# Two row tiles of a head pair in one attention step, with shared logits banks

**Profiler page.** One profiled execution on the slowest core, in us unless ns is written; L12 is line 12 of the kernel. 1 busy time (PEld: TensorE's weight loads), 2 busy tenths in 40 slices (PEclk: granted clock), 3 DMA queues, 4 the chain that ended last, 5 costly groups with the idle time before them and its releaser, 6 DMA issues.

```text
span 1567.7 us, 20230 instructions
## 1 busy us (share of the span) xinstructions
PE 1439.9 (92%) x8408; PEld 1011.8 (65%) x8408; DVE 785.8 (50%) x1518; ACT 314.1 (20%) x664; POOL 11.8 (1%) x21
## 2 busy tenths in 40 slices
PE   9999999999999999999999999999999577567577
PEld 6798898999445998898998446755544233233132
DVE  4888567756666977668656656535321000000001
ACT  3235430122002226330221002335400000000000
POOL 0000000000000000000000001000000000000000
PEclk9999999999999999999999999999999788788799
DMA  9574334444553534344444457556899999999998
GB/s 341 178 266 161 108 108 161 161 162 162 188 187 102 188 109 161 108 161 160 163 162 162 163 192 215 161 215 219 315 379 426 427 428 427 427 427 428 426 419 317
DMA packets 113916, 379.14 MB, mean 242 GB/s; under 512 B 10504, under 2 KB 22920, under 8 KB 103168
## 3 DMA queue, kind: packets, MB, share of 16 engines
q1 hardware_dynamic: 111952, 369.55, 61.9%
q0 software_dynamic: 1872, 8.27, 1.7%
HBM read 376.18 MB, written 5.72 MB: 244 GB/s over the span
## 4 chain that ended last, share of the span: by engine, by line
PE 79%; DMA 18%; SPq 2%; DVE 0%; issue 0%; ACT 0%; DVEq 0%
DMA ring<-in_w 17%; PE bank L1567 13%; PE bank L1620 12%; PE bank L1393 9%; PE bank L1194 7%; PE bank L1201 6%; PE bank L1317 4%; PE bank L1770 4%; PE bank L1365 3%; PE bank L1341 2%; PE bank L1669 2%; PE bank L1540 1%; PE bank L1542 1%; SPq L979 1%; PE bank L1267 1%; DMA hT<-in_w 1%
## 5 line engine op out<-in xcount | busy, mean ns | idle before, releaser
L1770 PE MATMUL bank<-ring,region 128*32 128x512 f32 x208 | 115.2, 717 | 50.7 <-DMA region<-in_w 50.7
L1770 PE MATMUL bank<-region 128*32 128x512 f32 x512 | 115.4, 721 | 47.0 <-DMA ring<-in_w 47.0
L1620 PE MATMUL bank<-region 128*128 128x512 f32 x320 | 140.6, 592 | 0.0
L1194 PE MATMUL bank<-hT,ring 128*128 128x256 f32 x512 | 114.8, 380 | 0.0
L1620 PEld LDWEIGHTS bank<-region 128*128 128x128 f32 x320 | 60.5, 190 | 74.6 <-issue 74.6
L1194 PEld LDWEIGHTS bank<-hT,ring 128*128 128x128 f32 x512 | 95.6, 190 | 12.9 <-issue 0.3
L1567 PE MATMUL bank<-region 128*128 128x128 f32 x768 | 100.5, 275 | 0.0
L1567 PEld LDWEIGHTS bank<-region 128*128 128x128 f32 x768 | 93.0, 192 | 0.0
L1770 PEld LDWEIGHTS bank<-region 128*32 128x32 f32 x512 | 28.8, 130 | 90.4 <-issue 90.4
L1770 PEld LDWEIGHTS bank<-ring,region 128*32 128x32 f32 x208 | 25.6, 129 | 86.4 <-issue 86.4
L3047 DVE TENSOR_TENSOR region<-bank,region 128x512 f32<-128x512 f32 x8 | 5.5, 692 | 135.0 <-ACT region L2188 135.0
(11 more groups left out here) (501 smaller groups left out, 2621.4 us busy)
## 6 DMA issues: line engine op xcount, KB each, us to landing
region<-in_w SPq DMA_DIRECT2D x43, 2048.0 KB, 38.6
ring<-in_w SPq DMA_DIRECT2D x30, 2048.0 KB, 37.9
ring<-in_w_in SPq DMA_DIRECT2D x26, 2048.0 KB, 8.2
ring<-in_w_up SPq DMA_DIRECT2D x16, 2048.0 KB, 8.0
ring<-in_w_down SPq DMA_DIRECT2D x32, 1024.0 KB, 6.3
own_slot<-in_w SPq DMA_DIRECT2D x7, 2048.0 KB, 43.8
ring<-in_w_out SPq DMA_DIRECT2D x6, 2048.0 KB, 8.0
region<-in_w SPq DMA_DIRECT2D x22, 512.0 KB, 9.4
```

Of the source, the lines that this page charges most:

```text
L1194: t = mm(b[:, 0:T], w[:, k, :], act[:, k, :], start=(k == 0), stop=(k == KD - 1))
L1620: t = mm(b[:, :], left[:, t2, :], right[:, t2, :], start=(c4 == 0 and t2 == 0), stop=(c4 == 7 and t2 == 1))
L1770: t = mm(b[32 * e:32 * e + 32, :], xg[:, k, 32 * e:32 * e + 32], four[e][c][:, 512 * (k % 2):512 * (k % 2) + 512], start=(k == 0), stop=(k ...
```

**Starting point.**

| | before |
|---|---|
| median of 3 runs | 1570.65 us (1568.99 to 1571.13) |
| profiled execution, its own time | 1569.52 us |
| its span in the profile | 1567.7 us |
| PE (TensorE) busy | 1439.9 us, 92% |
| PE weight loads busy | 1011.8 us, 65% |
| DVE (VectorE) busy | 785.8 us, 50% |
| ACT (ScalarE) busy | 314.1 us, 20% |
| DMA | 379.14 MB, mean 242 GB/s |
| chain that ended last | PE 79%, DMA 18%, SyncE's queue 2% |

**Task.**

```python
score = where(s_pos <= t_pos, score, NEG)              # indexer
top_score, top_idx = lax.top_k(score, k_top)           # 64 of up to 256 keys
logits = einsum('bqhd,bqkd->bhqk', q, k[top_idx]) * D ** -0.5
p = softmax(where(valid, logits, NEG))
out = einsum('bhqk,bqkd->bqhd', p, v[top_idx])
```

```python
p = softmax(q @ k_window * scale + rpb)                # neighbourhood, 8 heads
p_m = softmax(q @ k_mem * scale)                       # memory, 4 heads
x = x + concatenate([out_na, out_dil, out_mem]) @ w_out
x = x + hierarchical_moe(rms_norm(x))
```

**Change tried.** Neighbourhood, memory and selected-key attention take a head pair's two row tiles as one unit: both tiles' logits of a head lie in one bank, and the turned probabilities of a head lie in one bank, so a unit takes two banks at `dl` and two at `dt`. Softmax statistics stay one for each head and tile, so VectorE and ScalarE still run one instruction of 128 or 256 columns for each. The values' product takes both tiles' rows in one instruction. Dilated attention (units 0 to 3 of the second block) keeps its form. The second block goes from 16 units to 10, a layer from 6 to 3, and the step lists are written anew. The core of the diff:

```diff
-DIL_UNITS, NA_UNITS = 4, 12
+DIL_UNITS, NA_UNITS, UNITS = 4, 8, 10
 # block2_steps
-    s += turns(0, 1) + [p1[3], ("sg", 5)] + p2[:2] + turns(2, 3) + p2[2:3] + turns(10, 11) + p2[3:] + [("tb",)]
-    s += unit(4) + unit(5)       # unit(u): dl u, dn u-1, dt u-2, dp u-3
-    fill = {6: w(0, 0, 4), 7: w(0, 1, 4), 8: w(0, 0, 5), 9: w(0, 1, 5)}
-    for k in range(4):
-        fill[10 + 2 * k], fill[11 + 2 * k] = w(0, 0, k), w(0, 1, k)
-    for u in range(6, 19):
-        four = unit(u)
-        s += four[:1] + fill.get(u, []) + four[1:]
-    s += w(0, 0, 6) + w(0, 1, 6) + w(1, 0, 4, 5, 0, 1) + w(0, 0, 7) + w(0, 1, 7) + w(1, 0, 2, 3, 6, 7)
+    s += turns(0, 1) + [p1[3], ("sg", 5)] + p2[:2] + turns(2, 3) + p2[2:3] + turns(10, 11) + [("tb",), ("dl", 4)] + p2[3:]
+    s += [("dn", 4)] + w(0, 0, 4) + w(0, 1, 4) + [("dl", 5)] + w(0, 0, 5) + [("dt", 4)]
+    fill = [w(0, 1, 5) + w(0, 0, 0), w(0, 1, 0) + w(0, 0, 1), w(0, 1, 1) + w(0, 0, 2), w(0, 1, 2) + w(0, 0, 3)]
+    for u in range(6, UNITS):
+        one, other = [[st] for st in fill[u - 6]]
+        s += [("dn", u - 1), ("dl", u), ("dp", u - 2)] + one + [("dt", u - 1)] + other
+    s += [("dn", UNITS - 1), ("dp", UNITS - 2)] + w(0, 1, 3) + w(1, 0, 4) + [("dt", UNITS - 1)] + w(0, 0, 6) + w(0, 1, 6)
+    s += [("dp", UNITS - 1)] + w(1, 0, 5, 0, 1) + w(0, 0, 7) + w(0, 1, 7) + w(1, 0, 2, 3, 6, 7)
 # mixer_steps
-    att = attn_steps(N_DSA // 2 * NT)
+    early = [[dl[0]], [dl[1]], [dn[0]], [dt[0], dn[1]], [dl[2]], [dt[1]], [dn[2]]]
+    late = [[], [], [], [], [dp[0]], [], [dp[1]]]
     for j in range(LEVELS):
         s.append(("lm", j))
-        s += att[at:at + early]
+        s += early[j]
         s += [("hx",)] if j == 0 else [("hl", j, 0)] ...
-        s += att[at + early:at + n]
+        s += late[j]
         s += g(2 if j < 2 else 1)
-    s += att[18:20] + gm(4, 0, *GATE_ORDER[:4]) + [att[20], ("on",), att[21]] + gm(4, 0, *GATE_ORDER[4:])
-    s += [("gw", 5), ("gc", 4, 0)] + att[22:] + gm(4, 1, *GATE_ORDER) + ...
+    s += gm(4, 0, *GATE_ORDER[:4]) + [dt[2], ("on",)] + gm(4, 0, *GATE_ORDER[4:])
+    s += [("gw", 5), ("gc", 4, 0), dp[2]] + gm(4, 1, *GATE_ORDER) + ...
 # TensorE
+                elif kind == "dt" and at.both(u):
+                    pe.wait_ge(probs_ready, U + 1)
+                    for hh in range(2):
+                        b, to = bank_of((at.tag, "dt", u, hh)), 0
+                        for kt in range(NT):
+                            for _, off, w in at.spans(u):
+                                if P * kt < w:
+                                    t = turn(b[:, to:to + P], p[:, c:c + P], ident)
+                                    to += P
+                        full(t, (at.tag, "dt", u, hh))
                 elif kind == "dp":
+                    if at.both(u):
+                        for kt in range(NT):
+                            for hh in range(2):
+                                t = mm(o_, segs[0][hh][kt], at.prT[U % 2][:, c:c + (late if kt else T)],
+                                       start=(kt == 0), stop=(kt == NT - 1), skip_group_check=True)
 # ScalarE
                     for hh in range(2):
                         act.wait_ge(*bk.freed((at.tag, "dl", u, hh)))
-                        t = A_(p, p, ACT.Exp, bias=nmax[:, U % 3, hh:hh + 1], scale=-1.0, ...)
+                        for m, (_, off, cols) in enumerate(at.spans(u)):
+                            t = A_(p, p, ACT.Exp, bias=nmax[:, U % 3, c:c + 1], scale=-1.0, ...)
 # VectorE: the same inner loop over at.spans(u) in dl and in dn
```

More of the change, by code:

```diff
@@ L134, in turns @@
         return [("pt", c2) for c2 in pairs]
-    def unit(u):
-        return [st for st in (("dl", u), ("dn", u - 1), ("dt", u - 2), ("dp", u - 3))
-                if (st[1] >= NA_UNITS - 8) and st[1] < 16]
     def w(n, i, *ks):
@@ L231, in mixer_steps @@
     s += [("u", c) for c in range(3)] + g(2) + [("hs",), ("lv", 0), ("lv", 1), ("o", 0), ("o", 1)] + g() + [("o", 2)]
-    att = attn_steps(N_DSA // 2 * NT)
-    at = 0
+    dl, dn, dt, dp = [[(kind, u) for u in range(N_DSA // 2)] for kind in ("dl", "dn", "dt", "dp")]
+    early = [[dl[0]], [dl[1]], [dn[0]], [dt[0], dn[1]], [dl[2]], [dt[1]], [dn[2]]]
+    late = [[], [], [], [], [dp[0]], [], [dp[1]]]
     for j in range(LEVELS):
-        n = 3 if j < 4 else 2
         s.append(("lm", j))
-        early = n if j in (4, 6) else n - 1
-        s += att[at:at + early]
+        s += early[j]
         s += [("hx",)] if j == 0 else [("hl", j, 0)] if j < LEVELS - 1 else [("hl", j, 0), ("hl", j, 1)]
@@ L241, in mixer_steps @@
             s.append(("lv", j + 2))
-        s += att[at + early:at + n]
-        at += n
+        s += late[j]
         s += g(2 if j < 2 else 1)
     s += [("gt",), ("gw", 4), ("ho",)]
-    s += att[18:20] + gm(4, 0, *GATE_ORDER[:4]) + [att[20], ("on",), att[21]] + gm(4, 0, *GATE_ORDER[4:])
-    s += [("gw", 5), ("gc", 4, 0)] + att[22:] + gm(4, 1, *GATE_ORDER) + [("gc", 4, 1), ("gs",), ("gf", 4, 0), ("gf", 4, 1)]
+    s += gm(4, 0, *GATE_ORDER[:4]) + [dt[2], ("on",)] + gm(4, 0, *GATE_ORDER[4:])
+    s += [("gw", 5), ("gc", 4, 0), dp[2]] + gm(4, 1, *GATE_ORDER) + [("gc", 4, 1), ("gs",), ("gf", 4, 0), ("gf", 4, 1)]
     s += gm(5, 0, *GATE_ORDER) + [("gc", 5, 0), ("gf", 5, 0)] + gm(5, 1, *GATE_ORDER[:3]) + [("oht", 0), ("oht", 1)]
@@ L376, in build @@
         top8 = s_(8)
-        mx = s_(3, 2, 2)
-        nmax, esum, rsum = s_(3, 2), s_(3, 2), s_(3, 2)
+        nmax, esum, rsum = s_(3, 4), s_(3, 4), s_(3, 4)
         seg_ss, seg_sd, seg_r = s_(NT, 12), s_(NT, 12), s_(NT, 12)
@@ L412, in build @@
         osT, odT, ohT = A.cut(3, T), A.cut(3, T), A.cut(2, T)
-        prb = [Cutter(region, REGION, at_sbA + 512 * j).cut(512) for j in range(3)]
+        prb = [Cutter(region, REGION, at_sbA - 768 + 768 * j).cut(768) for j in range(3)]
         at_prT = A.at
         rel += [Cutter(region, REGION, A.at + T * j).cut(T) for j in range(2)]
-        prT = [A.cut(512) for _ in range(2)]
+        prT = [Cutter(region, REGION, A.at + 768 * j).cut(768) for j in range(2)]
+        A.at += 1024
         at_hsg = A.at
@@ L675, in build @@
                 elif s[0] == "dt":
-                    bk.give((l, "dt", s[1], 0))
-                elif s[0] == "dp" and s[1] % 2 == 0:
-                    bk.give((l, "pair", s[1] // 2), long=True, told=False)
+                    for g in range(2):
+                        bk.give((l, "dt", s[1], g))
+                elif s[0] == "dp":
+                    bk.give((l, "pair", s[1]), long=True, told=False)
             for m in range(KD):
@@ L716, in __init__, with both, spans, width @@
                 self.prb, self.prT, self.pair_out = prb, prT, pair_out
-            def tiles(self, u):
-                return 1 if self.tag != 2 and self.duos[u][1] == 0 else NT
+            def both(self, u):
+                return len(self.duos[u][1]) == NT
+            def spans(self, u):
+                if not self.both(u):
+                    return [(self.duos[u][1][0], 0, self.width(u))]
+                first = P if self.tag != 2 else T
+                return [(0, 0, first), (1, first, T)]
+            def width(self, u):
+                segs, tiles = self.duos[u][0:2]
+                if self.both(u):
+                    return T + (P if self.tag != 2 else T)
+                return P * self.key_tiles(u) * len(segs)
+            def key_tiles(self, u):
+                return 1 if self.tag != 2 and self.duos[u][1] == (0,) else NT
+            def sums(self, u):
+                return 2 * len(self.duos[u][1])
+            def turn_banks(self, u):
+                return 2 if self.both(u) else len(self.duos[u][0])
+            def pair(self, u):
+                return sum(len(d[1]) for d in self.duos[:u]) // NT
+            def starts_pair(self, u):
+                return self.duos[u][1][0] == 0
+            def ends_pair(self, u):
+                return self.duos[u][1][-1] == NT - 1
         def heads_of(bufs, col):
             return [[b[:, col + HD * hh:col + HD * hh + HD] for b in bufs] for hh in range(2)]
-        dsa, dpl = [], N_DSA // 2 * NT
+        dsa, dpl = [], N_DSA // 2
         for l in range(DEPTH):
             duos = []
-            for u in range(dpl):
-                pair, i = u // 2, u % 2
+            for pair in range(dpl):
                 v = [[dv[:, kt, :] for kt in range(NT)]] * 2
-                duos.append(([v], i, [negsel[:, i, 0:P * (i + 1)]] * 2, [(RT[:, pair, :], RT[:, 3, 0:P * (i + 1)], 0)]))
+                duos.append(([v], (0, 1), [[negsel[:, i, 0:P * (i + 1)] for i in range(NT)]] * 2,
+                             [(i, RT[:, pair, :], RT[:, 3, 0:P * (i + 1)], P * i) for i in range(NT)]))
             dsa.append(Attention(l, l * dpl, duos, lambda u: prb[u % 3], prT, lambda pair: odT[:, pair, :]))
@@ L740, in build @@
                     vs = [heads_of(PPi, 1024 + P * pair)]
-                    products = [(PTt(pair), PTt(4 + pair), 0)]
```

(106 more changed lines are left out.)

**Estimate beforehand.** The prediction took TensorE to bound the layers and the second block. With the second block about even, 2.6 us from the layers and 0.8 from expert weights made 3.4 us less: 1567.2 us, range 1563.5 to 1571.2.

**Outcome.** Change in run time: +0.17%.

| | before | after |
|---|---|---|
| median of 12 runs | 1570.68 us (1568.85 to 1571.21) | 1573.18 us (1571.23 to 1574.66) |
| ratio, 95% interval | | 1.0017 (1.0010 to 1.0025) |
| profiled execution's span | 1567.7 us | 1570.8 us |

The account below looks back on a forecast made before the run.

Parts of the forecast that it names:

- The two layers gain 1.3 us each on a saturated engine, and keep it all: In each layer nine visits become six, at about 0.4 us each: 1.3 us a layer, 2.6 together, all kept.
- Entering and leaving half-array products costs about 0.2 us, and six pairs give 3.0: Second block's attention: entering costs 0.16 to 0.20 us, leaving 0.19; paid once a pair, not twice, six pairs save 3.0.
- ScalarE's copy stands behind four exponentials and costs 0.6 us in three steps and 1.1 in one, 2.9 in all, so that the second block ends about even: Second block: a pair's output copy comes behind four exponentials instead of two; new waits of about 2.9 us offset 3.0 saved.
- The last logits come 2 us earlier and free room for expert weights, worth 0.8: End of second block's attention: logits about 2 us earlier let expert weights, whose transfers pace the end, gain 0.8 us.
- The way to the other side: Doubled ScalarE and VectorE bursts delay TensorE 1.5 us in each of four steps, layers stall too: 1574; slower 0.12.

**Why the prediction was wrong.**

The prediction was 1567.2 us, 3.4 less than before; measured were 1573.18, 2.5 more. The main cause of the outcome is that TensorE got new waits that cost more than the fewer steps saved: one of 1.0 us in each layer, for a PSUM bank that VectorE had not yet read, and four of 0.29 to 0.45 us in the second block, for a copy that ScalarE does too late, besides 1.9 us at the start of that attention. They turned a saving into a loss of 1.3 us in the span, the time from the first instruction to the last; another 1.2 to 1.3 us lie outside the span, where the cause is open. With the last turn of each layer put ahead of the gate products, and ScalarE's copy ahead of the exponentials, the same merged steps take 1568.38 us against 1570.40, a ratio of 0.9987 (0.9978 to 0.9996), with the part outside the span still in them.

- **The two layers gain 1.3 us each on a saturated engine, and keep it all.** This step failed, and it is the largest. The saving itself was sized well: with the one turn moved, each layer's stretch is 78.95 us against 80.14 before, 1.2 less. That all of it is kept was wrong. A saturated engine keeps a saving only while everything it waits for keeps its distance. The step list also deals out the PSUM banks, in a ring of six. Taking the turns as two banks between other products handed the next gate product a bank whose sums VectorE had not yet read, and it stood 1.0 us; the layer took 80.2 us. With the layers' half of the change alone the kernel took 1570.70 us against 1570.44. Moving the turn also brought VectorE's sums 4 us earlier, so how much of the wait is due to the bank and how much to the late sums is not separated.

- **Entering and leaving half-array products costs about 0.2 us, and six pairs give 3.0.** This held; half-array products are the logits and the values, which use half of TensorE's rows or columns each. In the changed kernel a recurrence product behind no half-array product takes 0.89 us and one behind it 1.09. The Trainium skill, in TensorEngine Tiling (Array Packing), under Key Properties, says that a change of the tiling mode drains TensorE; the two durations agree with that. With ScalarE's copy put first the second block's stretch is 0.74 us shorter than before, under 2.6 us of waits where there were 0.3, so the merged steps gave 3.0.

- **ScalarE's copy stands behind four exponentials and costs 0.6 us in three steps and 1.1 in one, 2.9 in all, so that the second block ends about even.** This step failed by what it left out. The copy's waits are real: with the copy put first the four are gone and the stretch falls by 1.95 us. Their sum was near: 0.29 and three times 0.45 us of idle time, each with 0.26 of restart behind it (the output piece takes 1.12 to 1.13 us after the wait, and 0.86 without one), make 2.7. No step took 1.1, so that is partly luck. Not in the sum were two waits at the start of this attention. The first values wait 1.36 us for ScalarE's copy of the turned probabilities, which stands behind four exponentials too. The first logits wait 0.54 us, as they now come right behind the turns of queries and keys, whose copy they need; the kernel before had 0.30 there. These 1.6 us made the stretch 1.21 us longer instead of even. ScalarE working its list in order is what the Trainium skill states in PSUM — Partial Sum Buffer, under Engine vs sequencer instructions (its queue is strictly first in, first out); the trace, where the copy comes up only once the exponentials are done, agrees.

- **The last logits come 2 us earlier and free room for expert weights, worth 0.8.** This step failed too. They came 0.6 us earlier, counted from the start of the block, and the part from the experts to the end took 416.9 us against 416.8. With the turn and the copy moved they came 2.6 us earlier, and that part took 417.0: an earlier end of the logits gave nothing there.

- **The way to the other side** was named with stalls of 1.5 us in each of the four steps of the second block, stalls in the layers too, and a time of 1574. The time fits by luck, as half of the loss lies outside the span. The stalls in the four steps were 0.55 to 0.7 us, restart included. The layers did stall, but no account had the bank that the gate product waited for. The diff shows the move of the turn among the gate products; the ring could have been walked.

Left open: the 1.2 to 1.3 us outside the span, for which the prediction had no term. The time exceeds the span by 1.7 to 1.9 us in the kernel before and with either half of the change alone, and by 2.7 to 3.5 us with both halves, whether or not the turn or the copy is moved. What sets it, no run shows.

**What to carry to other kernels.**

Where a static list of steps also deals out buffers in a ring, moving or merging a step can move every later step to another buffer: walk the ring, and ask for each product which use it follows and whether that has been read by then. Moving a step in a list that all engines share moves the other engines' work as well, here by 4 us, so such an edit can remove a wait in two ways at once. When steps are merged, look at each engine's own order: a small copy that something waits for soon belongs ahead of a long burst, and on an engine that works in order only the list can put it there. A wait on a saturated pipeline costs its idle time and a restart behind it, here 0.26 us at an output piece. Compare the time with the span before looking for a loss in the trace: half of this one is not in it.

**What the runs showed of the hardware that was not expected.**

The granted clock falls to half, 1.2 GHz, in the router, where TensorE's work stands in short pieces between VectorE's (before the change TensorE was busy 3.30 of the 5.00 us from 1127 to 1132), and the stretch at half speed is not of one length in these kernels. By windows of 1 us it lasted 6.8 us in the kernel before, and in the changed one with the turn and the copy moved, and 10.2 us in the changed kernel as it is, for the same instructions. In wider windows (window, length, busy us of each engine with instructions, granted clock, DMA share, GB/s), the kernel before:

```profile
1132.00:1137.00 5.00, 4.39 (x18) 3.99 (x18) 2.30 (x12) 1.58 (x3) 0.00 (x0) 0.50 0.94 376
1137.00:1142.00 5.00, 4.21 (x32) 1.77 (x36) 2.63 (x14) 0.00 (x0) 0.00 (x0) 0.86 0.31 76
```

And the changed kernel:

```profile
1132.00:1137.00 5.00, 3.68 (x13) 2.50 (x12) 3.19 (x20) 2.79 (x4) 0.00 (x0) 0.51 1.02 412
1137.00:1142.00 5.00, 4.41 (x24) 2.09 (x23) 3.12 (x17) 0.00 (x0) 0.00 (x0) 0.50 0.43 173
```

The first expert products then ran at half speed to their end: 3.35 us for the sixteen that the chain shows, against 2.46 before. Where the stretch falls matters too: with the layers' half of the change alone it lasted 6.8 us again, but began 3 us later, and the router and the first experts took 0.8 us longer than before. What sets its length and place, no run here shows. A difference of 0.9 us in this part between two single executions should not be put down to a change elsewhere.
